# The last gate, projection and normalisation of a two-block transformer kernel, reordered by token blocks, with the last projection in two pieces

**Profile.** How to read it: one execution, slowest core, us unless ns; L and a number is a source line. 1 busy time by engine, 2 the same in 40 slices (tenths; PEclk the granted TensorE clock), 3 DMA queues, 4 the chain that set the end, 5 groups by cost and what they waited for, 6 DMA issues and landing times.

```text
span 1303.8 us, 20802 instructions
## 1 busy us (share of the span) xinstructions
PE 1287.1 (99%) x8248; PEld 1147.3 (88%) x8248; DVE 926.5 (71%) x1132; ACT 675.8 (52%) x793; POOL 43.4 (3%) x69
## 2 busy tenths in 40 slices
PE   9999999999999999999999999999999999999997
PEld 8898888888988888888898999999999889999995
DVE  4748665667566766658776887777886768877775
ACT  6645444445565444446454654444655546544455
POOL 0000000000133000001000000000200000000000
PEclk9999999999999999999999999999999999999999
DMA  9734655554433655553544355555445525555520
GB/s 379 268 119 170 250 194 194 193 194 163 160 130 130 223 189 186 186 187 134 203 170 145 137 186 193 193 187 183 177 168 169 190 105 195 196 176 185 192 97 33
DMA packets 34545, 232.36 MB, mean 178 GB/s; under 512 B 4016, under 2 KB 4272, under 8 KB 7344
## 3 DMA queue, kind: packets, MB, share of 16 engines
q1 hardware_dynamic: 31104, 219.17, 46.3%
q10 hardware_dynamic: 3376, 12.29, 2.9%
HBM read 228.29 MB, written 1.05 MB: 176 GB/s over the span
## 4 chain that ended last, share of the span: by engine, by line
PE 89%; DVE 5%; ACT 3%; issue 1%; DMA 0%; ACTq 0%; DVEq 0%
PE ring L409 20%; PE ring L405 11%; PE ring L315 8%; PE ring L317 8%; PE ring L316 8%; PE acc L473 5%; PE acc L471 5%; PE acc L472 5%; PE acc L315 3%; PE acc L317 3%; PE acc L316 3%; DVE wlo L307 2%; ACT whi L299 1%; PE ring L471 1%; PE ring L472 1%
## 5 line engine op out<-in xcount | busy, mean ns | idle before, releaser
L307 DVE TENSOR_TENSOR wlo<-raw,whi 128x2048 fp32r<-128x2048 f32 x203 | 465.3, 2297 | 116.3 <-ACT whi L299 115.9
L299 ACT CAST whi<-raw 128x2048 fp32r<-128x2048 f32 x200 | 380.9, 1908 | 117.4 <-PE ring L317 62.0
L409 PE MATMUL ring<-xs,whi 128*128 128x512 f32 x1152 | 288.5, 392 | 0.0
L409 PEld LDWEIGHTS ring<-xs,whi 128*128 128x128 f32 x1152 | 207.2, 189 | 37.1
L315 PE MATMUL ring<-xs,whi 128*128 128x256 f32 x752 | 217.5, 289 | 1.9 <-DVE xs L1741 0.8
L316 PE MATMUL ring<-xs,whi 128*128 128x256 f32 x752 | 212.6, 283 | 0.0
L317 PE MATMUL ring<-xs,wlo 128*128 128x256 f32 x752 | 212.6, 283 | 0.0
L405 PEld LDWEIGHTS ring<-xs,wlo 128*128 128x128 f32 x1152 | 155.6, 191 | 10.7 <-DVE wlo L307 1.2
L405 PE MATMUL ring<-xs,wlo 128*128 128x256 f32 x1152 | 161.8, 283 | 0.0
L315 PEld LDWEIGHTS ring<-xs,whi 128*128 128x128 f32 x752 | 143.9, 191 | 8.6 <-issue 3.6
L316 PEld LDWEIGHTS ring<-xs,whi 128*128 128x128 f32 x752 | 144.0, 192 | 0.6 <-issue 0.5
(11 more groups left out here) (333 smaller groups left out, 1798.5 us busy)
## 6 DMA issues: line engine op xcount, KB each, us to landing
raw<-wstream SPq DMA_DIRECT2D x206, 1024.0 KB, 4.8
sq<-lnp ACTq DMA_DIRECT2D x3, 1024.0 KB, 4.8
raw<-wstream SPq DMA_DIRECT2D x4, 256.0 KB, 5.2
hT<-xT ACTq DMA_DIRECT2D x4, 256.0 KB, 5.4
raw<-wstream SPq DMA_DIRECT2D x2, 512.0 KB, 8.4
hT<-xtok ACTq DMA_DIRECT2D x1, 1024.0 KB, 18.9
misc<-decay ACTq DMA_DIRECT2D x1, 1024.0 KB, 4.8
kT<-lnp ACTq DMA_DIRECT2D x1, 1024.0 KB, 4.9
```

The costliest lines, as they stand in the source:

```text
L299: act.copy(whi[:, c % SPLIT, :], raw[:, c % RAW, :]).then_inc(hi_made, 1)
L307: dve.tensor_tensor(wlo[:, c % SPLIT, :], raw[:, c % RAW, :], whi[:, c % SPLIT, :].bitcast(f32), ALU.subtract).then_inc(lo_made, 1)
L409: mm = pe.matmul(bank(b + t), wh[:, w], xs[:, k, :, :].rearrange("p a s -> p (a s)"), start=False, stop=k == NT - 1, skip_group_check=True)
```

**Timings so far.**

- time, median of 3 runs: 1306.44 us (1305.99 to 1306.83)
- span of the profiled execution, first to last instruction: 1303.8 us
- the profiled execution's own total time: not recorded with the profile; the median less the span is 2.64 us
- PE busy in the span: 1287.1 us (99%)
- DVE, ACT, POOL busy: 71%, 52%, 3%
- last matmul starts at: 1295.01 us
- first output transfer is issued at: 1299.12 us

**Task.**

```python
gate = jax.nn.sigmoid(rms_norm(h, ple_norm_w[i]) @ w_ple_gate[i])
h = h + gate * (p[i] @ w_ple_proj[i])
...
return rms_norm(h, final_norm_w)
```

**Change tried.** It reorders the last five chunks and the work on them.

- The stream: g+2 is now the gate's chunk for half 1, first half of the contraction; g+3 is the projection; g+4 stays.
- PE: `gate_rows(0)`, `turned_h`, `gate_rows(1)`, `gate_rows(2)`, projection of tiles (0,0) and (1,0), `gate_rows(3)` for token block 0, projection of (0,1), `gate_rows(3)` for block 1, and last the projection of (1,1) in two pieces of 256 columns (`last_projected`). `token_squares` stands after 18 matmuls of `gate_rows(1)` instead of 12, writes to a bank of `acc`, and waits for the copies of h (`h_kept`) as well; the wait for `rs_made` ahead of `gate_rows(2)` is gone.
- DVE: the order of its list up to the last split is the same. After it, tile (1,1) is gated in two pieces (`last_gated`), DVE sums the squares of the second piece itself and adds them to the other sums, and it scales two output tiles instead of three.
- ACT: sums the squares of only the first 256 columns of tile (1,1), after the root of block 0.
- POOL: multiplies tile (0,1) by the gains and scales it (two new instructions).
- The transfer of the gains counts on `gb_in` instead of `fin_in`.

```diff
-C_PROJ = [C_GATE[0] + 4, C_GATE[1] + 2]
-C_END = [C_GATE[1] + j for j in (0, 1, 3, 4)]
+C_PROJ = [C_GATE[0] + 4, C_GATE[1] + 3]
+C_END = [C_GATE[1] + j for j in (0, 1, 2, 4)]
...
-            for made, n, t, e in ((out_made, 2, 0, 0), (out_made, 3, 0, 1), (out_scaled, 1, 1, 0), (out_made, 4, 1, 1)):
+            for made, n, t, e in ((out_made, 1, 0, 0), (end_pooled, 1, 0, 1), (out_scaled, 1, 1, 0), (out_made, 2, 1, 1)):
...
-                    if between is not None and (i, t) == (2, 0):
+                    if between is not None and (i, t) == (3, 0):
...
                 pe.wait_ge(sq_summed, 6)
+                pe.wait_ge(h_kept, 4)
                 for t in range(2):
-                    mm = pe.matmul(bank(3)[:, t:t + 1], sq[:, 0, t * 128:t * 128 + 128], ones[:, 0:1], start=t == 0,
+                    mm = pe.matmul(acc_bank(3)[:, t:t + 1], sq[:, 0, t * 128:t * 128 + 128], ones[:, 0:1], start=t == 0,
...
+            def last_projected():
+
+                pe.wait_ge(rs_made, 6)
+                pe.wait_ge(sig_made, 4 + 1)
+                wh, wl = whi[:, C_PROJ[1] % SPLIT, :], wlo[:, C_PROJ[1] % SPLIT, :]
+                for q in range(2):
+                    o = (bank(0) if q else acc_bank(3))[:, 0:256]
+                    for k in range(2):
+                        w = slice(k * D + 512 + q * 256, k * D + 768 + q * 256)
+                        mm = three(o, hhi[:, 2, k, 128:256], hlo[:, 2, k, 128:256], wh[:, w], wl[:, w], k == 0, k == 1,
+                                   skip_group_check=True)
+                    mm.then_inc(*((chunk_used if q else proj_done), 1))
 
             gate_rows(0)
             turned_h()
-            gate_rows(1, token_squares)
-            projected_rows()
-            pe.wait_ge(rs_made, 6)
+            gate_rows(1, between=token_squares)
             gate_rows(2)
-            gate_rows(3)
+            projected_rows(0, 0)
+            projected_rows(1, 0)
+            gate_rows(3, (0,))
+            projected_rows(0, 1)
+            gate_rows(3, (1,))
+            last_projected()
...
-            act.wait_ge(chunk_used, C_END[3] + 1)
+            act.wait_ge(chunk_used, C_PROJ[1] + 1)
             gate_made(1, 1)
             load_exp_ln()
-            act.wait_ge(end_bias, 1)
+            act.wait_ge(end_stat, 2)
             token_root(0)
-            own.sync(token_sum(1, 1))
+            act.wait_ge(y_made, 4 * 6 + 4)
+            own.sync(act.activation(sqf[:, D + 512:D + 768], qf[:, D + 512:D + 768], ACT.Square,
+                                    accum_out=ln_st[:, 1, 1:2]))
+            act.wait_ge(end_stat, 3)
             token_root(1)
...
-            split_lo(dve, C_END[2])
+            split_lo(dve, C_PROJ[1])
             for t in range(2):
                 gated_rows(t, 0)
             split_lo(dve, C_END[3])
...
-            for t in range(2):
-                gated_rows(t, 1)
-            dve.wait_ge(y_made, 4 * 6 + 4)
-            for t, e in ((0, 0), (0, 1), (1, 1)):
-                dve.wait_ge(end_rs, t + 1)
-                dve.scalar_tensor_tensor(yf[:, tok(t, e)], qf[:, tok(t, e)], ln_st[:, t, 4:5],
-                                         fin_gain[:, e * 512:e * 512 + 512], ALU.mult, ALU.mult).then_inc(out_made, 1)
+            gated_rows(0, 1)
+            last_gated(0)
+            last_gated(1)
+            dve.wait_ge(y_made, 4 * 6 + 5)
+            dve.wait_ge(end_stat, 2)
+            own.sync(dve.scalar_tensor_tensor(sqf[:, D + 768:2 * D], qf[:, D + 768:2 * D], 1.0, qf[:, D + 768:2 * D],
+                                              ALU.mult, ALU.mult, accum_out=ln_st[:, 1, 3:4]))
+            dve.scalar_tensor_tensor(ln_st[:, 1, 2:3], ln_st[:, 1, 3:4], 1 / D, ln_st[:, 1, 2:3], ALU.mult,
+                                     ALU.add).then_inc(end_stat, 1)
+            dve.wait_ge(end_rs, 1)
+            scaled_rows(0, 0)
+            dve.wait_ge(end_rs, 2)
+            scaled_rows(1, 1)
...
+            pool.wait_ge(gb_in, 5 * 16)
+            pool.wait_ge(y_made, 4 * 6 + 3)
+            own.sync(pool.tensor_tensor(kf[:, tok(0, 1)], qf[:, tok(0, 1)], fin_gain[:, 512:1024], ALU.mult))
+            pool.wait_ge(end_rs, 1)
+            pool.tensor_scalar(yf[:, tok(0, 1)], kf[:, tok(0, 1)], ln_st[:, 0, 4:5], None, ALU.mult).then_inc(end_pooled, 1)
```

More of the change, by code:

```diff
@@ L1003, in _, with gate_rows @@
                 ple_projection(C_PROJ[L], L)
-            def gate_rows(j, between=None):
+            def gate_rows(j, ts=(0, 1), between=None):
                 c, second = C_END[j], j % 2
@@ L1009, in gate_rows @@
                 wh, wl = whi[:, c % SPLIT, :], wlo[:, c % SPLIT, :]
-                for i, t in ([(i, t) for i in range(4) for t in range(2)] if j < 2 else
-                             [(i, t) for t in range(2) for i in range(4)]):
+                for i, t in ([(i, t) for i in range(4) for t in ts] if j < 2 else [(i, t) for t in ts for i in range(4)]):
                     kk, at, w = 4 * second + i, slice(t * 128, t * 128 + 128), slice(i * 512, i * 512 + 512)
@@ L1018, in gate_rows @@
                                kk == NT - 1, skip_group_check=True)
-                    if j == 3 and (i, t) == (3, 0):
-                        mm.then_inc(end_half, 1)
-                mm.then_inc(chunk_used, 1)
+                if 1 in ts:
+                    mm.then_inc(chunk_used, 1)
+                else:
+                    mm.then_inc(end_half, 1)
             def turned_h():
@@ L1035, in token_squares, with projected_rows @@
                 pe.wait_ge(sq_summed, 6)
+                pe.wait_ge(h_kept, 4)
                 for t in range(2):
-                    mm = pe.matmul(bank(3)[:, t:t + 1], sq[:, 0, t * 128:t * 128 + 128], ones[:, 0:1], start=t == 0,
+                    mm = pe.matmul(acc_bank(3)[:, t:t + 1], sq[:, 0, t * 128:t * 128 + 128], ones[:, 0:1], start=t == 0,
                                    stop=True, skip_group_check=True)
                 mm.then_inc(var_done, 1)
-            def projected_rows():
-                c = C_PROJ[1]
-                pe.wait_ge(lo_made, c + 1)
+            def projected_rows(t, half):
+                pe.wait_ge(lo_made, C_PROJ[1] + 1)
                 pe.wait_ge(p_lo, 2)
-                for half in range(2):
-                    for t in range(2):
-                        pe.wait_ge(h_kept, 2 * half + t + 1)
-                        mm = rows_half(1, c, t, half, hhi[:, 2, :, :], hlo[:, 2, :, :], True, True)
-                        mm.then_inc(*((chunk_used if half and t else proj_done), 1))
+                rows_half(1, C_PROJ[1], t, half, hhi[:, 2, :, :], hlo[:, 2, :, :], True, True).then_inc(proj_done, 1)
+            def last_projected():
[9 more added lines that the diff above has]
+                    mm.then_inc(*((chunk_used if q else proj_done), 1))
             gate_rows(0)
             turned_h()
-            gate_rows(1, token_squares)
-            projected_rows()
-            pe.wait_ge(rs_made, 6)
+            gate_rows(1, between=token_squares)
             gate_rows(2)
-            gate_rows(3)
+            projected_rows(0, 0)
[4 more added lines that the diff above has]
+            last_projected()
         @block.scalar
@@ L1545, in _ @@
                     act.wait_ge(r_m, RET_H * DEPTH)
-                    act.dma_start(fin_gain, fin).then_inc(fin_in, 16)
+                    act.dma_start(fin_gain, fin).then_inc(gb_in, 16)
                 ffn(L)
@@ L1586, in token_root @@
                 act.activation(r, r, ACT.Exp, scale=-0.5).then_inc(end_rs, 1)
-            split_hi(act, C_PROJ[1])
+            split_hi(act, C_END[2])
             squares_of_h(5)
@@ L1593, in _ @@
                     act.copy(qf[:, tok(t, e)], acc_bank(2 * t + e)).then_inc(h_kept, 1)
-            split_hi(act, C_END[2])
+            split_hi(act, C_PROJ[1])
             act.wait_ge(var_done, 6)
-            power(r_col[:, :], bank(3)[:, 0:2], 1 / D, RMS_EPS).then_inc(rs_made, 1)
+            power(r_col[:, :], acc_bank(3)[:, 0:2], 1 / D, RMS_EPS).then_inc(rs_made, 1)
             act.wait_ge(rs_made, 6)
@@ L2235, in gated_rows, with last_gated, scaled_rows @@
             def gated_rows(t, half):
-                at, n = tok(t, half), 2 * half + t + 1
-                dve.wait_ge(*((proj_done, 3 + n) if n < 4 else (chunk_used, C_PROJ[1] + 1)))
-                dve.wait_ge(sig_made, 4 + n)
+                at = tok(t, half)
+                dve.wait_ge(proj_done, 3 + 2 * half + t + 1)
+                dve.wait_ge(sig_made, 4 + 2 * half + t + 1)
                 own.sync(dve.tensor_tensor(kf[:, at], kf[:, at], acc_bank(2 * t + half), ALU.mult))
                 dve.tensor_tensor(qf[:, at], qf[:, at], kf[:, at], ALU.add).then_inc(y_made, 1)
-            split_lo(dve, C_END[2])
+            def last_gated(q):
+                at = slice(D + 512 + q * 256, D + 768 + q * 256)
+                dve.wait_ge(*((chunk_used, C_END[3] + 1) if q else (proj_done, 3 + 4)))
+                dve.wait_ge(sig_made, 8)
```

(23 more changed lines are left out.)

6 lines of the change are left out of this document (3 added, 3 removed).

**Estimate beforehand.** PE was taken as the bound, busy 1287.1 of 1303.8 us. Terms -0.54 + 3.96 + 0.08 (narrower last projection) - 1.07 + 0.40 = +2.83, added to the median 1306.44, gave 1309.3 us; range 1307.9 to 1311.4.

**After the run.** About level: a run takes 0.33% more time than it did.

| | before | changed |
|---|---|---|
| median | 1306.20 us (1305.91 to 1306.83, 6 runs) | 1310.63 us (1310.40 to 1311.08, 6 runs) |
| span of the profiled execution | 1303.8 us | 1309.4 us |
| its own time | not recorded | 1311.08 us, the longest of the six |

The ratio is 1.0033, 95% interval [1.0023, 1.0043]: slower by 4.43 us. The side, slower, had been given 0.61, and 1310.63 lies in the range of 1307.9 to 1311.4. But the likeliest case gave 1309.3. What came is that case and the first rival on top of it, the clock that drops in the new gap (0.27, 1310.9).

A forecast was written before the change was run, and what follows sets the result against it.

The forecast's parts named there:

- the likeliest case: Whole kernel: gap in PE with the clock staying full, 2.83 us slower, 1309.3 us; chance 0.52.
- the first rival: Matmuls behind PE's new gap: clock falls to 1.2 GHz, PE loses 1.6 us more, 1310.9 us; chance 0.27.
- The small sums: In `gate_rows(1)`: six more matmuls ahead of the sums remove PE's idle wait for DVE, gain 0.54 us.
- The late split: PE waits for DVE's split of chunk g+4 behind two gated tiles: 3.86 us idle plus 0.10 restart, 3.96.
- no gap: Rival: g+4's low part is ready when PE wants it, the 3.96 falls away, 1305.3 us; chance 0.04.
- The tail: From PE's end to the first output transfer: 2.81 us instead of 3.88, gain 1.07.
- POOL's hold-up: POOL's scaling delays DVE's 128x1 step or scaling near the end: 0.4 us, between 0 and 0.64.
- POOL's multiplication: Tile (0,1) times gains on POOL while DVE waits: takes 0.64 to 1.3 us, has room, costs zero.
- The sum without the clock: Span of the whole kernel with the clock staying full: +2.83 us, 1303.8 to 1306.6.
- The rest of PE. 12 + 6 + 12 matmuls: 6.80: PE's matmuls behind the gap, before the last projection: 6.80 us.
- one fall is one sample ... the margin is 0.4: Argument against the clock dropping in the gap: one fall seen about 3.26 us after draining, gap 3.70.

The follow-up runs named there:

- experiment 5: Kernel before the change, only the small sums moved to after 18 matmuls instead of 12; 1305.99 us, ratio 0.9996.
- experiment 3: The changed kernel again without an edit, for a second profile of the gap; 1311.55 us, ratio 1.0039 to the kernel before.
- Experiment 1: Changed kernel with DVE's last split (chunk g+4) ahead of the two gated tiles of column half 0; 1305.19 us, ratio 0.9989 to the kernel before.
- experiment 6: Experiment 1's kernel with tile (0,1) scaled on DVE and POOL's two operations removed; 1304.47 us, ratio 0.9987 to the kernel before the change.
- experiment 2: The filled gap: changed kernel plus 8 unused products of 256 columns on PE ahead of its wait for the last split; 1309.04 us, ratio 1.0019.
- experiment 4: Changed kernel with DVE's last split between the two gated tiles of column half 0; 1308.12 us, ratio 1.0013 to the kernel before.
- 8: Experiment 1's kernel with the last projection, its gating and its sum of squares in one piece of 512 columns; 1304.40 us, ratio 0.9987.
- experiment 9: Edits of experiments 1, 6 and 8 together on the changed kernel: one-piece last projection, no POOL operations; 1304.57 us, ratio 0.9985.

**Why the prediction was right, and where not.**

**The small sums, -0.54:** measured -0.58, and -0.59 alone (experiment 5).

**The late split, +3.96:** measured 3.86 of idle time, as forecast, and 0.10 for the restart at full clock (0.33 against 0.2267, experiment 3), released by line 307, with DVE's two tiles directly ahead of it. Experiment 1 shows that this place in DVE's list is the cause, and that rival "no gap" would indeed have given its 1305.3: it measured 1305.19.

**The tail, -1.07, and POOL's hold-up, +0.40:** together -0.67 against -0.89 measured, 0.22 better than the sum. POOL's share was 0.36, at the place that was named, the 128x1 step (experiment 6). Most of the 0.22 lies in that step too: it was put at 0.21 and a wait of 0.03, but without POOL DVE's next operation starts 0.07 behind it (1297.60, 1297.67). POOL's multiplication, costed at nothing between bounds of 0.64 and 1.3, took 1.29 in the first experiment's profile and was done at 1293.94 there, 2.6 us before POOL's scaling: nothing waited. The Trainium skill, SBUF — State Buffer, section "SBUF: two separate sides", says that an operation of DVE with two inputs in SBUF and one of POOL that reads SBUF exclude each other for a whole instruction. The 0.52 against 0.16 agrees with an exclusion, for a step one column wide. That it lasts for the whole instruction is not seen here: beside the rest of POOL's 1.64 us DVE's scalings took 0.74 to 0.75 each, as they did before the change.

**The sum without the clock, +2.83:** the filled gap gave +2.60, [+1.3, +3.8] by its interval. Its terms came out one by one, so this is no luck of terms that cancel.

**The step that failed** is "The rest of PE. 12 + 6 + 12 matmuls: 6.80", which holds only at full clock, and behind it the chance of 0.27 for the rival. That chance rested on "one fall is one sample ... the margin is 0.4": the one fall seen before, about 3.26 us after the last matmul had drained, was taken for a delay that a gap of 3.70 would barely exceed. There is no such fixed delay in these runs. In the two profiles of the changed kernel the fall came 2.15 us after the drain, and 5.1 us after it with work already begun again, and it cost 2.46 and 1.62. So the rival was right that the gap brings the clock down and that matmuls behind it run at twice 0.2267, which the prediction had named as the sign against its likeliest case. Its price of 1.6 is the second of these costs and too small for the first, and it had the clock fall inside the gap only. By the times the clock cost 1.83 (4.43 - 2.60) and 2.67 (5.27 - 2.60). The Trainium skill, TensorE: Matmul & The Clock Gate, section "Why this matters for your kernels", warns of such idle gaps; here it was the better guide than the single fall read from the trace, and experiment 4 has a fall in a gap shorter than those that it warns of, 2.35 us of idle time.

**What to carry to other kernels.**

When a reordering moves an engine's input ahead, move what that engine needs to make it as well: DVE's list is in order, and a split left behind two tiles that wait for PE's newest result made PE wait for DVE. The sign to look for is long idle time ahead of the tiles (6.32 us here) with ready work queued behind them. And price a new gap in PE twice, once as idle time and once as matmuls at half clock; here the second was 1.6 to 2.7 us on top of 3.9. Spreading the last scalings over a third engine gained nothing that the times show (experiments 1 and 6, 8 and 9), since POOL and DVE held each other up.

**What was not expected of the hardware.**

**The time from the last matmul to the fall of the clock is not constant.** By the granted clock of the stretch from PE's drain to the end of the span it was, after the last matmul of the program, 2.0 us (experiment 6), 2.3 (experiment 2), 3.5 (experiment 9), 3.8 (experiment 1), 4.5 (changed kernel) and 5.0 (experiment 3), to within 0.2. A single profile gives one draw of it. The stretch in experiment 2 (0.65 over 7.50 us is 0.30 x 7.50 = 2.25 at full clock):

```profile
1299.50:1307.00 7.50, 0.00 (x1) 0.00 (x0) 3.46 (x8) 2.77 (x8) 1.65 (x1) 0.65 0.37 140
```

And in experiment 3 (0.66 x 7.52 = 4.96):

```profile
1301.08:1308.60 7.52, 0.00 (x0) 0.00 (x0) 3.45 (x8) 2.77 (x8) 1.64 (x1) 0.83 0.37 139
```

**The clock can fall after the work has begun again.** In experiment 3 it was full for the whole gap and for 1.4 us of matmuls behind it, and only then fell.

**How long it stayed low differed:** 3.4 us in the profiles of experiments 3 and 4, 6.8 us in the changed kernel's first profile, twice as long, although PE had been at work without a pause for 5.3 us of it. Why one came back so much later is not settled here.
